# VectorE normalises the finished rows one by one between the first three column pairs of the next feed-forward tile

## The chip, the cores and the metric

The kernel runs on one core of a Trainium2 chip. A core has a matrix engine (TensorE, PE in the profile; its weight loads are PEld), VectorE (DVE), ScalarE (ACT), GpSimd (POOL) and SyncE (SP), which here issues nearly all transfers between memory and the core's SBUF. Each engine works through its own instructions in order and waits on semaphores that the others count up. The metric is the device time of one execution in microseconds; three runs of the kernel before gave 2698.82, 2701.76 and 2703.56 us.

## The reference, cut to what matters

One decoder layer on 2048 rows of 1024 numbers in float32: token mixing, cross-attention and a gated feed-forward part with a causal filter of three taps over the rows. Each of the three adds a normalised result to its input:

```
x = x + rms_norm(mix(rms_norm(x, g1)), g2)
x = x + rms_norm(cross_attention(rms_norm(x, g3)), g4)
h = rms_norm(x, g5)
u = causal_dwconv(h @ w_up, w_conv)          # w_up: 1024 x 5632, w_conv: 3 taps a column
gate, val = split(u)                         # 2816 columns each
y = (silu(gate) * val) @ w_down              # w_down: 2816 x 1024
x = x + rms_norm(y, g6)
```

The change concerns the last line of the attention and the feed-forward part: `x + rms_norm(y, g)`.

## The kernel before, in words

The rows are worked in four tiles of T = 512, each as four blocks of 128 rows (a block is called a row r below, 128 x 1024 numbers). The stages run one after the other: preparation, mixing (four tiles), attention (ATTN, four tiles), feed-forward (FFN, four tiles). In the FFN the first three tiles are a hardware loop (`Fori`) and the last is written out behind it.

**Split products.** A product in float32 is made from three products of rounded operands: each operand is a rounded high half and a remainder (low half). `products` (L1404) issues the three matmuls.

**Weight slots.** Weights come in slots of 128 x 1024 numbers (512 KB). An FFN tile has 66: 22 slots of `w_up` (two for each of eleven column pairs: one gate block and one value block of 128 columns), 11 slots of `w_down`, and the same again for the second half of the columns. A slot goes through these steps:

- SyncE loads it into one of four buffers `raw` (`load`, L469). The load of slot n waits until slot n-4 is split. SyncE runs ahead: at step i of a tile it issues the load of slot i + 10, beyond the tile's end those of the next tile.
- ScalarE rounds it into one of four buffers `pair` (`hi`, L632). It does so three slots ahead of the slot that it is about to take out of PSUM (`AHEAD`).
- GpSimd subtracts and so makes the low half (`lo`, L601).
- PE multiplies it: 24 matmuls of 512 columns (`column_slot`, L1414, for `w_up`).

**A column pair.** Slots 2n and 2n+1 give pair n. On ScalarE, for each of the two: `hi` of the slot three ahead, then a copy of the finished product out of PSUM (L935). Then VectorE filters both (two tensor_scalar at L1350, four multiply-adds at L1353), ScalarE applies the silu (L938), VectorE multiplies (L1358), ScalarE rounds (L940), VectorE makes the low half (L1106). ScalarE stands in order through all of it: `hi` of slot 2n+5 comes behind the rounding of pair n, and `hi(10)` stands between the copies of slots 6 and 7, the two of pair 3.

**The end of a tile.** When PE has the last `w_down` product of a tile, it goes on with slot 0 of the next one. Meanwhile ScalarE sums squares (L653), and VectorE runs `new_rows` (L1072): an inverse root on tiny operands, then for each row a scaling (L1081) and an addition to the tile's input `xt` (L1084, L1088), and counts up `x_new` when the last row is added. Only then does it turn to pair 0 of the next tile. The last tile of the attention ends in the same way ahead of the first FFN tile.

**SyncE at that place.** At the end of a tile's steps (`body`, L520), when the load of slot 9 of the next tile has been issued, comes `store_rows` (L535): wait for `x_new`, then store 2 MB of `xt`. Then, in the next tile's step 0, the load of slot 10, the wait for `x_new` again, the load of the gain (512 KB), and the 2 MB of the rows after (`xh`). Steps 1 and 2 load slots 11 and 12, then 2 MB for `xt`.

The whole text of the functions that the diff touches:

Of the kernel before, what the change touches and what calls it, by code (L numbers as in the profile page):

```python
# [28 lines left out]
ALU = mybir.AluOpType  # L29
# [35 lines left out]
def build(nc, x, mem, mem_norm, mix_pre_norm, mix_post_norm, w_in, pool_maps, pool_scale,  # L65
# [234 lines left out]
    with ExitStack() as ctx:  # L300
# [670 lines left out]
        @block.vector  # L971
        def _(ve):

            steps = Plan([STEPS_PREP, STEPS_MIX, STEPS_MIX, STEPS_MIX_LAST, STEPS_ATTN, STEPS_FFN], TILES)
            now = [PREP, 0, 0]

            def begin(p, t):
                now[:] = [p, t, 0]

            def step(ins):  # L980
                ins.then_inc(dve_step, 1)
                now[2] += 1

            def settle(back=0):

                ve.wait_ge(dve_step, steps.at(*now) - back)
# [5 lines left out]
            def end():  # L992
                assert now[2] == steps.per[now[0]], (now[0], now[2])
# [75 lines left out]
            for k in range(KD):  # L1069
                lo_item(PREP, 0, 2 * KD + 1 + k, item[PREP]["row", k], hT[:, 1, k, :], hT[:, 0, k, :], par_at["mix_pre"] + k)  # L1070

            def new_rows(p, t, y, by_row=False):  # L1072

                ve.wait_ge(act_step, squares.at(p, t, result_squares(p, t) + 8))
                two = ss.rearrange("p (r h) -> p r h", h=2)
                chain(nc.vector.tensor_tensor(rs, two[:, :, 0], two[:, :, 1], ALU.add))  # L1076
                rsqrt(rs, rs, D)
                ve.wait_ge(gain_in, step_tile.at(p, t, 1) * 16)
                ve.wait_ge(xt_in, step_tile.at(p, t, 1) * 16)
                for r in range(RB):  # L1080
                    step(nc.vector.scalar_tensor_tensor(y[:, r, :], y[:, r, :], rs[:, r:r + 1], gain[:, :], ALU.mult, ALU.mult))  # L1081
                    if r:
                        settle(1)
                        added = nc.vector.tensor_tensor(xt[:, r - 1, :], xt[:, r - 1, :], y[:, r - 1, :], ALU.add)  # L1084
                        if by_row:
                            added.then_inc(x_new, 1)
                settle()
                nc.vector.tensor_tensor(xt[:, RB - 1, :], xt[:, RB - 1, :], y[:, RB - 1, :], ALU.add).then_inc(x_new, 1)  # L1088
# [8 lines left out]
            def freed(p, t, i):  # L1097

                ve.wait_ge(col_free[bank_of(p, i)], uses_of(p, t, i) + 1)

            def lo_y(p, t, n, dst, hi, src):

                if p in MIXES:
                    n = MIX_HIS.index(("y", n))
                ve.wait_ge(hi_written, his.at(p, t, n) + 1)
                nc.vector.tensor_tensor(dst, src, hi.bitcast(F32), ALU.subtract).then_inc(lo_written, 1)  # L1106
# [167 lines left out]
            mix(MIX_LAST, 0)  # L1274


            def attn(t):
                begin(ATTN, t)

                def exps_done(half, r):  # L1280

                    if half:
                        ve.wait_ge(acc_free[r], acc.at(ATTN, t, S1_USE) + 2)
                    else:
                        freed(ATTN, t, S0_COL + r)

                def maxima(half):
                    for r in range(RB):
                        if r < RB - 1:
                            ve.wait_ge(acc_full, accf.at(ATTN, t, half * (RB - 1) + r) + 1)  # L1290
                        else:
                            slot_full(ve, ATTN, t, half * KD // 2 + KD // 2 - 1)
                        if half:

                            exps_done(0, r)
                        src = accb[r] if half else colb[bank_of(ATTN, S0_COL + r)]
                        chain(nc.vector.tensor_reduce(nmax[:, r, :], src[:, :].rearrange("p (h m) -> p h m", h=2), AXX, ALU.max))  # L1297
                        nc.vector.tensor_scalar(nmax[:, r, :], nmax[:, r, :], -SCALE, None, ALU.mult).then_inc(nmax_ready, 1)

                def normalise(half):  # L1300
                    for r in range(RB):
                        exps_done(half, r)
                        chain(nc.vector.reciprocal(rsum[:, r, :], esum[:, r, :]))
                        for e in range(2):
                            h = 2 * half + e
                            ins = nc.vector.tensor_scalar(prob[:, r, h * M:(h + 1) * M], prob[:, r, h * M:(h + 1) * M],  # L1306
                                                          rsum[:, r, e:e + 1], None, ALU.mult)
                        ins.then_inc(prob_ready, 1)

                maxima(0)  # L1310
                normalise(0)
                for k in range(4):
                    lo_item(ATTN, t, k, PROB_COL + k, act[:, 1, k, :], act[:, 0, k, :])
                maxima(1)
                normalise(1)
                for k in range(4, KD):
                    lo_acc(ATTN, t, k, k % RB, act[:, 1, k, :], act[:, 0, k, :])
                next_rows(ATTN, t)
                for k in range(KD):
                    lo_acc(ATTN, t, KD + k, k % RB, hT[:, 1, k, :], hT[:, 0, k, :], par_at[next_pre(ATTN, t)] + k)  # L1320
                new_rows(ATTN, t, xh)
                end()

            with ve.Fori(0, NT - 1) as t:
# [1 line left out]
            attn(NT - 1)  # L1326


            nc.vector.memset(halo[:, :, :], 0.0).then_inc(conv_ready, 1)
            ve.wait_ge(conv_ready, 1)  # L1330

            def ffn(t):
                begin(FFN, t)
                for q in range(2):
                    for j in range(GF):
                        n = q * GF + j
                        f = GF * q + j
                        u = uf[:, j % 2, :, :]
                        hs = halo.rearrange("p (g f) h -> p g f h", g=2)[:, :, f, :]

                        step(nc.vector.tensor_copy(u[:, :, 0:HS], hs))
                        freed(FFN, t, q * 2 * GF + 2 * j)
                        freed(FFN, t, q * 2 * GF + 2 * j + 1)
                        settle()
                        for k in (2, 0, 1):
                            for e in range(2):
                                base = par_at["ffn2"] if k == 2 else par_at["ffn01"] + k * 2 * KF
                                w = par[:, base + f + KF * e:base + f + KF * e + 1]
                                if k == 2:
                                    step(nc.vector.tensor_scalar(cv[:, e, :], u[:, e, k:k + T], w, None, ALU.mult))  # L1350
                                else:
                                    settle(1)
                                    step(nc.vector.scalar_tensor_tensor(cv[:, e, :], u[:, e, k:k + T], w, cv[:, e, :],  # L1353
                                                                        ALU.mult, ALU.add))
                        settle()
                        nc.vector.tensor_copy(hs, u[:, :, T:LS]).then_inc(conv_ready, 1)  # L1356
                        ve.wait_ge(silu_done, pairs.at(FFN, t, n) + 1)
                        nc.vector.tensor_tensor(cv[:, 1, :], cv[:, 1, :], cv[:, 0, :], ALU.mult).then_inc(y_ready, 1)  # L1358
                        lo_y(FFN, t, n, act[:, 1, j, :], act[:, 0, j, :], cv[:, 1, :])
                    if q == 0 and not isinstance(t, int):  # L1360
                        next_rows(FFN, t)
                    if q == 1:
                        if not isinstance(t, int):
                            for k in range(KD):
                                next_head(FFN, t, 2 * GF, 2 * KF, k)
                        for half in range(2):
                            for r in range(RB):
                                if half == 1 and r == RB - 1:
                                    slot_full(ve, FFN, t, 6 * GF - 1)
                                else:  # L1370
                                    ve.wait_ge(acc_full, accf.at(FFN, t, 7 + 4 * half + r) + 1)
                                part_ = y_ffn[:, r, half * T:(half + 1) * T]
                                nc.vector.tensor_tensor(part_, part_, accb[r][:, :], ALU.add).then_inc(acc_free[r], 1)  # L1373
                new_rows(FFN, t, y_ffn, by_row=isinstance(t, int))
                if isinstance(t, int):
                    return
                end()

            with ve.Fori(0, NT - 1) as t:
                ffn(t)  # L1380
# [284 lines left out]
            ffn(NT - 1)  # L1665


STEPS_PREP, STEPS_MIX, STEPS_MIX_LAST, STEPS_ATTN, STEPS_FFN = 159, 180, 82, 45, 183


# [22 lines left out]
```

## Time and profile before

| what | value |
|---|---|
| median of three runs | 2701.76 us |
| the profiled execution's own time | 2692.88 us |
| its span in the trace | 2691.1 us |
| mean granted clock of TensorE | 0.982 of full |
| PE busy | 2558.1 us (95%) |
| DVE, ACT, POOL busy | 1579.5, 966.0, 977.0 us |
| chain that ended last | PE 75%, DVE 12%, issue 6%, DMA 3% |

Times in a trace are microseconds from the start of the span. A line of a timeline has start, duration, engine, line of the kernel, operation, output and inputs, how many instructions were merged (x2), and in brackets how long the engine had been idle and what released it. "issue" is idle time for which the profile shows no cause.

### The profile page before, as it was taken

How to read it: one execution, taken by the hardware profiler on the slowest of the kernel's cores; microseconds unless marked ns; L12 is line 12 of the kernel's file. 1: busy time of each engine (PE TensorE's matmuls, PEld its weight loads, DVE VectorE, ACT ScalarE, POOL GpSimd, SP SyncE). 2: the span in 40 equal slices, each digit the busy share in tenths (PEclk: the TensorE clock that was granted, in tenths of full speed). 3: DMA queues.
4: the chain of work that ended last, by engine and by line, in shares of the span. 5: the costliest groups of instructions: out<-in, count | busy, mean ns of one | idle time of the engine just before them, and what ended most of it. 6: DMA issues, size and time to landing. Idle time of an engine off the chain costs nothing.

```text
span 2691.1 us, 33391 instructions
## 1 busy us (share of the span) xinstructions
PE 2558.1 (95%) x11713; PEld 2120.8 (79%) x11713; DVE 1579.5 (59%) x2446; ACT 966.0 (36%) x1565; POOL 977.0 (36%) x394
## 2 busy tenths in 40 slices
PE   5899899999998998999999999999999999999997
PEld 5777788878877787777888878888878888778886
DVE  4988888777736547447626456446276264562462
ACT  4233322232235444453433433333434334233332
POOL 4452400000023443334444444534444444345342
PEclk8989999999999999999999999999999999999999
DMA  7587585665834525435333244333353332443331
GB/s 245 156 295 291 191 300 182 237 255 204 312 125 172 188 82 182 159 100 184 98 109 92 83 139 151 110 93 95 88 188 95 109 94 82 133 127 108 92 94 63
DMA packets 318418, 410.59 MB, mean 153 GB/s; under 512 B 12585, under 2 KB 235070, under 8 KB 305470
## 3 DMA queue, kind: packets, MB, share of 16 engines
q1 hardware_dynamic: 309709, 396.62, 44.4%
q10 hardware_dynamic: 8560, 12.06, 1.3%
q8 instruction: 85, 1.39, 0.2%
q14 instruction: 64, 0.52, 0.1%
HBM read 343.62 MB, written 65.01 MB: 152 GB/s over the span
## 4 chain that ended last, share of the span: by engine, by line
PE 75%; DVE 12%; issue 6%; DMA 3%; ACT 2%; POOL 1%; SPq 0%; DVEq 0%; ACTq 0%; POOLq 0%
PE colb L1407 15%; PE colb L1408 14%; PE colb L1409 14%; PE accb L1407 10%; PE accb L1408 10%; PE accb L1409 10%; DVE arena L1143 2%; PE colb L1444 2%; DVE xh L1081 1%; POOL pair L601 1%; DVE arena L1306 1%; DVE xh L1011 1%; DVE small L1297 1%; DVE arena L1081 1%; DMA raw<-in_xattn_wq 1%
## 5 line engine op out<-in xcount | busy, mean ns | idle before, releaser
L601 POOL TENSOR_TENSOR pair<-raw,pair 128x1024 fp32r<-128x1024 f32 x387 | 976.1, 2537 | 1683.5 <-ACT pair L632 1683.1
L1407 PE MATMUL colb<-hT,pair 128*128 128x512 f32 x1952 | 766.8, 393 | 20.1 <-issue 15.0
L1408 PE MATMUL colb<-hT,pair 128*128 128x512 f32 x1952 | 763.5, 391 | 0.0
L1409 PE MATMUL colb<-hT,pair 128*128 128x512 f32 x1952 | 763.1, 391 | 0.0
L632 ACT ACTIVATE pair<-raw 128x1024 fp32r<-128x1024 f32 x387 | 405.9, 1054 | 555.1 <-PE accb L1409 316.5
L1350 DVE TENSOR_SCALAR arena<-arena,par 128x512 f32<-128x512 f32 x176 | 245.6, 1435 | 375.9 <-ACT arena L935 375.4
L1407 PE MATMUL accb<-pair,act 128*128 128x512 f32 x1120 | 440.7, 394 | 19.0 <-issue 8.0
L1407 PEld LDWEIGHTS colb<-hT,pair 128*128 128x128 f32 x1952 | 368.9, 189 | 104.1 <-issue 27.6
L1408 PE MATMUL accb<-pair,act 128*128 128x512 f32 x1120 | 437.8, 391 | 0.0
L1409 PE MATMUL accb<-pair,act 128*128 128x512 f32 x1120 | 437.7, 391 | 0.0
L1409 PEld LDWEIGHTS colb<-hT,pair 128*128 128x128 f32 x1952 | 368.7, 189 | 77.5
L1408 PEld LDWEIGHTS colb<-hT,pair 128*128 128x128 f32 x1952 | 369.1, 189 | 75.6
L1143 DVE SCALAR_TENSOR_TENSOR arena<-arena,par 128x512 f32<-128x512 f32 x348 | 272.6, 857 | 0.0
L1407 PEld LDWEIGHTS accb<-pair,act 128*128 128x128 f32 x1120 | 211.4, 189 | 69.0 <-issue 17.6
L938 ACT ACTIVATE arena<-arena 128x512 f32<-128x512 f32 x88 | 55.6, 632 | 550.9 <-DVE arena L1356 550.9
L1409 PEld LDWEIGHTS accb<-pair,act 128*128 128x128 f32 x1120 | 211.4, 189 | 44.4
L1408 PEld LDWEIGHTS accb<-pair,act 128*128 128x128 f32 x1120 | 211.4, 189 | 42.4
L1353 DVE SCALAR_TENSOR_TENSOR arena<-arena,par 128x512 f32<-128x512 f32 x352 | 240.0, 740 | 0.0
L1106 DVE TENSOR_TENSOR act<-arena,act 128x512 fp32r<-128x512 f32 x120 | 88.0, 733 | 88.4 <-ACT act L940 61.5
L935 ACT ACTIVATE arena<-colb 128x512 f32<-128x512 f32 x176 | 103.0, 585 | 58.6 <-PE colb L1409 58.5
L1076 DVE TENSOR_TENSOR small<-small 128x4 f32<-128x4 f32 x12 | 2.0, 164 | 190.3 <-ACT junk L653 190.3
L1373 DVE TENSOR_TENSOR arena<-arena,accb 128x512 f32<-128x512 f32 x32 | 21.8, 688 | 137.6 <-PE accb L1409 137.6
(150 smaller groups left out, 2390.0 us busy)
## 6 DMA issues: line engine op xcount, KB each, us to landing
raw<-in_ffn_w_up SPq DMA_DIRECT2D x176, 512.0 KB, 3.8
pair<-kept SPq DMA_DIRECT2D x75, 1024.0 KB, 4.9
raw<-in_ffn_w_down SPq DMA_DIRECT2D x176, 256.0 KB, 2.9
kept<-pair SPq DMA_DIRECT2D x25, 1024.0 KB, 6.1
raw<-att_a SPq DMA_DIRECT2D x64, 256.0 KB, 3.0
raw<-att_b SPq DMA_DIRECT2D x64, 256.0 KB, 5.0
raw<-in_w_in SPq DMA_DIRECT2D x17, 512.0 KB, 7.1
xh<-in_x SPq DMA_DIRECT2D x4, 2048.0 KB, 14.5
```

What stands on the lines that cost most here:

```text
L601: nc.gpsimd.tensor_tensor(pair[:, b, 1, :], raw[:, r, :], pair[:, b, 0, :].bitcast(F32), ALU.subtract).then_inc(lo_done, 1)
L632: nc.scalar.activation(pair[:, b, 0, :], raw[:, r, :], ACT.Copy).then_inc(hi_done, 1)
L935: nc.scalar.activation(uf[:, j % 2, e, HS:LS], colb[bank_of(FFN, c)][:, :], ACT.Copy)\
L938: nc.scalar.activation(cv[:, 0, :], cv[:, 0, :], ACT.Silu).then_inc(silu_done, 1)
L1081: step(nc.vector.scalar_tensor_tensor(y[:, r, :], y[:, r, :], rs[:, r:r + 1], gain[:, :], ALU.mult, ALU.mult))
L1106: nc.vector.tensor_tensor(dst, src, hi.bitcast(F32), ALU.subtract).then_inc(lo_written, 1)
L1143: step(nc.vector.scalar_tensor_tensor(sums[k % 2], src, w, sums[k % 2], ALU.mult, ALU.add))
L1350: step(nc.vector.tensor_scalar(cv[:, e, :], u[:, e, k:k + T], w, None, ALU.mult))
L1353: step(nc.vector.scalar_tensor_tensor(cv[:, e, :], u[:, e, k:k + T], w, cv[:, e, :], ALU.mult, ALU.add))
L1407: nc.tensor.matmul(dst, sh, mh, start=first, stop=False)
L1408: nc.tensor.matmul(dst, sh, ml, start=False, stop=False)
L1409: return nc.tensor.matmul(dst, sl, mh, start=False, stop=last)
```

## The change

`new_rows` gets an argument `between`: a function that is called ahead of rows 1, 2 and 3. At the end of the last attention tile and of the first three FFN tiles it is called with the next tile's column pairs 0, 1 and 2, so that VectorE's order becomes: scale row 0; pair 0; scale row 1, add row 0; pair 1; scale row 2, add row 1; pair 2; scale row 3, add row 2, add row 3, count up `x_new`. The tile that follows begins with pair 3. The body of a pair moves, word for word, into a function `ffn_pair(t, n)`; the memset of the filter's halo moves ahead of the last attention tile's `new_rows`. The counts of VectorE's steps (`STEPS_PAIR`) are adapted. The other engines' programs are unchanged.

```diff
-            def new_rows(p, t, y, by_row=False):
+            def new_rows(p, t, y, by_row=False, between=None):
                 ...
                 for r in range(RB):
+                    if between is not None and r:
+                        between(r - 1)
                     step(nc.vector.scalar_tensor_tensor(y[:, r, :], y[:, r, :], rs[:, r:r + 1], gain[:, :], ALU.mult, ALU.mult))
                     if r:
                         settle(1)
                 ...
+            def ffn_pair(t, n):
+                q, j = divmod(n, GF)
+                f = GF * q + j
                 ...
             # at the end of attn(t):
-                new_rows(ATTN, t, xh)
+                if isinstance(t, int):
+                    nc.vector.memset(halo[:, :, :], 0.0).then_inc(conv_ready, 1)
+                    ve.wait_ge(conv_ready, 1)
+                    new_rows(ATTN, t, xh, between=lambda n: ffn_pair(0, n))
+                else:
+                    new_rows(ATTN, t, xh)
                 ...
-            nc.vector.memset(halo[:, :, :], 0.0).then_inc(conv_ready, 1)
-            ve.wait_ge(conv_ready, 1)
             # in ffn(t):
-                    for j in range(GF):
-                        n = q * GF + j
-                        ...
+                    for j in range(0 if q else LEAD, GF):
+                        ffn_pair(t, q * GF + j)
                 ...
-                new_rows(FFN, t, y_ffn, by_row=isinstance(t, int))
                 if isinstance(t, int):
-                    return
-                end()
+                    new_rows(FFN, t, y_ffn, by_row=True)
+                else:
+                    new_rows(FFN, t, y_ffn, between=lambda n: ffn_pair(t + 1, n))
+                    end()
```

## Rows read from the trace of the kernel before

**Rows 1.** The page, busy time by engine.

```profile
PE 2558.1 (95%) x11713; PEld 2120.8 (79%) x11713; DVE 1579.5 (59%) x2446; ACT 966.0 (36%) x1565; POOL 977.0 (36%) x394
```

**Rows 2.** Waits of PE alone: releaser, total us, times, longest.

```profile
PE colb L1407 <- issue: 15.0, 4, 5.0
```

**Rows 3.** Timeline of ScalarE around the second feed-forward tile's head.

```profile
1564.54 1.06 ACT L632 ACTIVATE pair<-raw 128x1024 fp32r<-128x1024 f32 x1 [4.38 <-PE accb L1409]
1569.98 1.06 ACT L632 ACTIVATE pair<-raw 128x1024 fp32r<-128x1024 f32 x1 [4.38 <-PE accb L1409]
...
1581.05 0.60 ACT L935 ACTIVATE arena<-colb 128x512 f32<-128x512 f32 x1 [1.36 <-PE colb L1409]
...
1597.21 1.04 ACT L632 ACTIVATE pair<-raw 128x1024 fp32r<-128x1024 f32 x1
...
1620.86 1.05 ACT L632 ACTIVATE pair<-raw 128x1024 fp32r<-128x1024 f32 x1
```

**Rows 4.** Timeline of PE, the first matmul of slots 0 and 5 there.

```profile
1569.85 0.47 PE L1407 MATMUL colb<-hT,pair 128*128 128x512 f32 x1
...
1600.78 0.77 PE L1407 MATMUL colb<-hT,pair 128*128 128x512 f32 x1 [3.45 <-issue]
```

**Rows 5.** Stretches: us, busy PE, PEld, DVE, ACT, POOL, clock, DMA share, GB/s.

```profile
1604.00:1606.00 2.00, 2.00 (x6) 1.56 (x5) 2.00 (x4) 0.00 (x0) 0.00 (x0) 0.50 1.05 419
...
1600.80:1607.10 6.30, 6.30 (x15) 4.95 (x16) 5.57 (x8) 0.63 (x1) 2.39 (x1) 0.51 0.80 286
```

**Rows 6.** Timeline of GpSimd there, low halves of slots 3, 4 and 5, 6.

```profile
1578.34 6.45 POOL L601 TENSOR_TENSOR pair<-raw,pair 128x1024 fp32r<-128x1024 f32 x2 [4.82 <-ACT pair L632]
1598.33 4.86 POOL L601 TENSOR_TENSOR pair<-raw,pair 128x1024 fp32r<-128x1024 f32 x2 [13.55 <-ACT pair L632]
```

**Rows 7.** Timeline of VectorE there: rows, pair 0, first multiply-adds of pair 3.

```profile
1576.70 2.48 DVE L1081 SCALAR_TENSOR_TENSOR arena<-arena,small,gain 128x1024 f32<-128x1024 f32 x2 [0.21 <-DVE small L1005]
1579.10 3.43 DVE L1084 TENSOR_TENSOR xt<-xt,arena 128x1024 f32<-128x1024 f32 x1
...
1589.26 1.21 DVE L1088 TENSOR_TENSOR xt<-xt,arena 128x1024 f32<-128x1024 f32 x1
...
1592.32 2.73 DVE L1353 SCALAR_TENSOR_TENSOR arena<-arena,par 128x512 f32<-128x512 f32 x4
...
1597.34 0.69 DVE L1106 TENSOR_TENSOR act<-arena,act 128x512 fp32r<-128x512 f32 x1 [0.70 <-ACT act L940]
...
1625.71 2.73 DVE L1353 SCALAR_TENSOR_TENSOR arena<-arena,par 128x512 f32<-128x512 f32 x4
```

**Rows 8.** Timeline of SyncE there: loads of slots 9, 10, 11 and the store.

```profile
1600.71 0.37 SPq L469 DMA_DIRECT2D raw<-in_ffn_w_up  x1
1601.25 0.45 SPq L538 DMA_DIRECT2D out_x<-xt  x1
1603.22 0.37 SPq L469 DMA_DIRECT2D raw<-in_ffn_w_up  x1
...
1611.83 0.37 SPq L469 DMA_DIRECT2D raw<-in_ffn_w_up  x1
```

**Rows 9.** Transfers of slots 9, 10, 11 there; last figure: us to landing.

```profile
raw<-in_ffn_w_up SPq DMA_DIRECT2D x1, 512.0 KB, 4.1
...
raw<-in_ffn_w_up SPq DMA_DIRECT2D x1, 512.0 KB, 9.2
...
raw<-in_ffn_w_up SPq DMA_DIRECT2D x1, 512.0 KB, 10.1
```

**Rows 10.** Timeline of VectorE at the first feed-forward tile's head.

```profile
1205.38 0.16 DVE L1076 TENSOR_TENSOR small<-small 128x4 f32<-128x4 f32 x1 [26.37 <-ACT junk L653]
...
1221.52 0.13 DVE L1329 MEMSET arena<- 128x88 f32 x1
...
1256.32 2.73 DVE L1353 SCALAR_TENSOR_TENSOR arena<-arena,par 128x512 f32<-128x512 f32 x4
```

**Rows 11.** Timeline of ScalarE there: the copy of slot 1.

```profile
1210.10 0.60 ACT L935 ACTIVATE arena<-colb 128x512 f32<-128x512 f32 x1 [0.95 <-PE colb L1409]
```

More of the change, by code:

```diff
@@ L972, in _ @@
         def _(ve):
-            steps = Plan([STEPS_PREP, STEPS_MIX, STEPS_MIX, STEPS_MIX_LAST, STEPS_ATTN, STEPS_FFN], TILES)
+            LEAD = 3
+            steps = Plan([STEPS_PREP, STEPS_MIX, STEPS_MIX, STEPS_MIX_LAST, STEPS_ATTN, STEPS_ATTN + LEAD * STEPS_PAIR, STEPS_FFN],
+                         TILES[:ATTN] + [NT - 1, 1, NT])
             now = [PREP, 0, 0]
             def begin(p, t):
-                now[:] = [p, t, 0]
+                final = p == ATTN and isinstance(t, int)
+                now[:] = [p + (final or p == FFN), 0 if final else t, 0]
             def step(ins):
@@ L1274, in _ @@
             mix(MIX_LAST, 0)
+            def ffn_pair(t, n):
+                q, j = divmod(n, GF)
+                f = GF * q + j
+                u = uf[:, j % 2, :, :]
+                hs = halo.rearrange("p (g f) h -> p g f h", g=2)[:, :, f, :]
+                step(nc.vector.tensor_copy(u[:, :, 0:HS], hs))
+                freed(FFN, t, q * 2 * GF + 2 * j)
+                freed(FFN, t, q * 2 * GF + 2 * j + 1)
+                settle()
+                for k in (2, 0, 1):
+                    for e in range(2):
+                        base = par_at["ffn2"] if k == 2 else par_at["ffn01"] + k * 2 * KF
+                        w = par[:, base + f + KF * e:base + f + KF * e + 1]
+                        if k == 2:
+                            step(nc.vector.tensor_scalar(cv[:, e, :], u[:, e, k:k + T], w, None, ALU.mult))
+                        else:
+                            settle(1)
+                            step(nc.vector.scalar_tensor_tensor(cv[:, e, :], u[:, e, k:k + T], w, cv[:, e, :],
+                                                                ALU.mult, ALU.add))
+                settle()
+                nc.vector.tensor_copy(hs, u[:, :, T:LS]).then_inc(conv_ready, 1)
+                ve.wait_ge(silu_done, pairs.at(FFN, t, n) + 1)
+                nc.vector.tensor_tensor(cv[:, 1, :], cv[:, 1, :], cv[:, 0, :], ALU.mult).then_inc(y_ready, 1)
+                lo_y(FFN, t, n, act[:, 1, j, :], act[:, 0, j, :], cv[:, 1, :])
             def attn(t):
@@ L1334, in ffn @@
                 for q in range(2):
-                    for j in range(GF):
-                        n = q * GF + j
[L1337 to L1359, printed above, removed]
+                    for j in range(0 if q else LEAD, GF):
+                        ffn_pair(t, q * GF + j)
                     if q == 0 and not isinstance(t, int):
@@ L1373, in ffn @@
                                 nc.vector.tensor_tensor(part_, part_, accb[r][:, :], ALU.add).then_inc(acc_free[r], 1)
-                new_rows(FFN, t, y_ffn, by_row=isinstance(t, int))
                 if isinstance(t, int):
-                    return
-                end()
+                    new_rows(FFN, t, y_ffn, by_row=True)
+                else:
+                    new_rows(FFN, t, y_ffn, between=lambda n: ffn_pair(t + 1, n))
+                    end()
             with ve.Fori(0, NT - 1) as t:
@@ L1665, in _ @@
             ffn(NT - 1)
+STEPS_PAIR = 7
 STEPS_PREP, STEPS_MIX, STEPS_MIX_LAST, STEPS_ATTN, STEPS_FFN = 159, 180, 82, 45, 183
```

## The prediction

> **What bounds the kernel now.** I read the page's table of engines first: PE is busy 2558.1 us, 95% of the span, DVE 59% and POOL 36% [rows 1]. A kernel like that gains only from holes in PE, so next the table of waits, PE alone: the largest entry in the feed-forward part is a matmul that waited four times, 15.0 us together, at most 5.0, for "issue", so for nothing that the view can name [rows 2]. The timeline puts these holes at the head of each of the four feed-forward tiles. I take the second tile as the example and call S = 1569.8 us the start of its first matmul. One weight slot takes 5.44 us: the splits of ScalarE, each released by PE, stand 1564.54 to 1569.98 apart [rows 3]. PE does slots 0 to 4 and stops until 1600.78 [rows 4], while by 5.44 a slot it could have begun slot 5 at S+27.2 = 1597.0. Slot 5 waits for its split: ScalarE asks for it (hi(5)) only behind the silu and the rounding of pair 0, at 1597.21 [rows 3], and GpSimd makes its low half from 1598.33 [rows 6]. Pair 0 was late because VectorE first normalised four rows and began pair 0's multiply-adds at 1592.32 [rows 7]. In the 6.3 us behind that hole the granted clock is 0.51 [rows 5], the lower level, 1.2 GHz.
>
> After that another loop sets the pace. The first multiply-add of pair 0 stands at 1592.32 and of pair 3 at 1625.71 [rows 7]: 33.4 for three pairs, 11.13 each, above the 10.88 that PE needs for two slots. The loop is VectorE's filter, silu, product, rounding, split, GpSimd's two subtractions, and again the filter, which can't start while GpSimd runs. So up to the end of the first group of eleven pairs PE follows the pairs, and **the start of pair 3's multiply-adds** is the time to compare: S+55.9 now.
>
> **The change part by part.** (a) Pair 0 moves ahead of rows 1 to 3. Row 0 ends about 1577.9 (two rows took 2.48 from 1576.70 [rows 7]); the copy of slot 1 starts at 1581.05 and takes 0.60 [rows 3]. GpSimd's two subtractions stretched to 6.45 from 1578.34 because rows ran against them [rows 6]; undisturbed they are 4.8, until 1583.1. The two tensor_scalar take 0.8, so the multiply-adds start at 1583.9 instead of 1592.3. From that start it is 5.7 to the end of the pair (1592.32 to 1597.34 + 0.69) and 6.0 to GpSimd's next subtraction (1598.33) [rows 6, 7]. Slot 5 is split by 1593.3, 3.7 us ahead of PE: the hole at slot 5 closes, in all four tiles.
>
> (b) Three rows now stand between pairs. A row's scaling or addition is 1.2 us, but 3.43 where GpSimd was at work (1579.10) [rows 7]: the two take turns, operation by operation. Pair 0 ends 1589.6. Row 1 scaled to 1590.9, subtraction to 1593.3, row 0 added to 1594.5, subtraction to 1596.9, multiply-adds of pair 1 at 1597.7, its end 1603.4. The same steps take pair 2 from 1611.4 to 1617.1. Then row 3 scaled 1.2, one subtraction 2.4, two additions 2.4: **the tile's rows are finished at 1623.1, S+53.3**, where they were finished at 1589.26 + 1.21 = 1590.5 [rows 7]. Slot 9's split ends 1620.8, PE wants it at S+49.0 = 1618.8: a hole of 2 us. Bounds: without any turn-taking pair 2 would end 1612.9 and the rows 1616.5; with one more subtraction of 2.4 in the way, 1625.5.
>
> (c) What waits for the finished rows is SyncE, whose queue of transfers is in program order: load of slot 9, wait for the rows, store of 2 MB, **load of slot 10**, gain, next tile's xh and xt, slots 11 and 12 among them. Before, the wait was over when SyncE came to it: it issued slot 9's load at 1600.71 (released by GpSimd), the store at 1601.25 and slot 10's load at 1603.22 [rows 8]. Now slot 9's load goes out about 1593 and SyncE stands until 1623.1. No other instruction on that queue can pass.
>
> Slot 10's load is asked for by ScalarE's hi(10), and the copy of slot 7, which pair 3 needs, stands behind hi(10) on ScalarE. Before, it was needed at 1620.86 [rows 3] and had landed at 1603.22 + 9.2 = 1612.4 [rows 8, 9]: 8.5 us of cover. Now the cover is gone. The landing: 11.2 us behind the store's issue, of which the load of slot 9, issued 0.54 ahead of the store, took about 1.25 of the queue (0.52 MB at the 0.42 MB per us of [rows 5]); slot 9 no longer stands there, so 10 us: 1633.1. Bounds: 4.5 if the load passed the store (0.5 behind it, and about 4 as slot 9's [rows 9]), 11.5 with the gain's bytes mixed in. Then the split 1.1, GpSimd 2.4, the tensor_scalar 0.8: multiply-adds of pair 3 at 1637.5, **S+67.7 instead of S+55.9, 12 us later**. PE ends slot 9 at 1626.2 and starts slot 10 at 1636.7: a hole of 10 to 11. The lower clock after it costs nothing more, since slot 10, 3 us slower, is still over when slot 11's split comes (1637.5 + 6.0 + 2.4 = 1645.9).
>
> One rule to weigh. A load landed 9.2 after its issue behind 2 MB, so I price the queue by rows [rows 9]. The Trainium skill, "DMA: Bandwidth & Descriptors", section "Where 436 GB/s comes from", gives a ceiling of 435 GB/s, by which 2.6 MB need 6.0 us, and with the 2.0 us of fixed cost of its section on the anatomy of one DMA 8 us; by it the loss would be 10 a tile, 40 in all.
>
> (d) Loads behind that. Slot 11 stands behind slot 10, gain and xh: before, its load was issued at 1611.83 [rows 8] and landed 10.1 later [rows 9], 20.7 after the store; without slot 9 ahead 19.4 after it, 1642.5, and hi(11) asks at 1642.4. I price it at nothing, at most 3 us a tile.
>
> (e) The head of the first feed-forward tile follows the last attention tile, with the same order. There the copy of slot 1 is at 1210.10 [rows 11] and pair 3's multiply-adds at 1256.32 [rows 10], 46.2 apart, against 44.7 in the example; the same steps give rows finished at 1253.8 and pair 3 at 1268.2: 12 again. The third and fourth heads repeat the second; the fourth has no xh load.
>
> (f) Free: the memset of the halo, 0.13 us [rows 10], moves under VectorE's wait of 26.37 us for the squares [rows 10]; without that cover it costs its 0.13 once. The number of instructions stays; a fetch of moved code could cost or save VectorE up to 1 us a tile, and I take nothing. The tail behind the last tile is unchanged.
>
> Sum: four heads, each 12 later: 2692.9 (the profiled execution's own time) + 48 = 2741. The median of the runs shown is 2701.8, 8.9 above that execution, so I name 2750. That holes of 3 to 5 us close is inside the 12, not an extra.
>
> **Rivals.** A: *the store is in nobody's way*. Decided at SyncE's wait: if slot 10 lands before ScalarE wants it (pair 2's rounding, about 1617), the rows must be finished by 1607, or the load must not stand behind them. Then pair 3 starts when VectorE has added row 3, 1623.1 + 0.8 = 1623.9 against 1625.7: 1.8 saved a tile, 7 in all, 2695. For it: the four holes are real and close [rows 2]. Against: the program order of SyncE, and pair 2 can't end before slot 5 is done, S+32.6 plus 8. B: *the turn-taking is smaller, or the load passes the store's data*: rows finished at 1616.5 or landing in 4.5: 6 us less a tile, 24 in all, 2726. Against: the 9.2 of a load behind a store where others take about 4 [rows 9]. C: *the loads of slots 11 to 13 are late as well*, behind 5.5 MB: 3 to 5 more a tile, 2766. For: the load issued 10.6 us after the store still took 10.1 [rows 8, 9]. D: *nothing measurable*: the delay shrinks to 1 a tile because slot 10 comes at the earliest that (b) and (c) allow together, 2706.
>
> **How the numbers follow.** Forecast 0.70, C 0.13, B 0.09, A 0.05, D 0.03. The range reaches into B and C: 2724 to 2768. A difference under 0.2% (5.4 us) can't be told from none here; A is just beyond it, D within: faster 0.04, same 0.04, slower 0.92.
>
> **What would show it.** Right: VectorE's pair 0 about 8 us earlier in each tile and rows scattered among pairs; no hole at slot 5; SyncE's store some 53 us behind S instead of 31.5; a PE hole of some 10 us ahead of slot 10, four times, released by a split whose ScalarE instruction waited for a DMA into raw. Wrong: slot 10's load issued ahead of the store; pair 3's multiply-adds less than 5 us later than S+56; or a second loss elsewhere, in the row slots or in attention.

## The result, and the profile after

| | before | after |
|---|---|---|
| median of three runs (from, to) | 2701.76 us (2698.82, 2703.56) | 2740.51 us (2739.84, 2740.79) |
| ratio after / before, 95% interval | | 1.0149 [1.0132, 1.0166] |
| profiled execution, its span | 2692.88, 2691.1 us | 2740.79, 2739.0 us |
| mean granted clock | 0.982 | 0.977 |

The change costs 38.8 us. The page after, engines (busy us, share of the span, instructions), against [rows 1]: PE is busy only 11 us longer in a span that is 48 us longer, so most of the loss is idle time.

```profile
PE 2569.5 (94%) x11713; PEld 2123.6 (78%) x11713; DVE 1599.2 (58%) x2446; ACT 966.7 (35%) x1565; POOL 986.2 (36%) x394
```

**One measure for all kernels.** The span also holds what lies ahead of the feed-forward part. In the ten traces of this case the tiny addition that opens `new_rows` of the last attention tile stands between 1205.4 [rows 10] and 1217.2 us, although the work ahead of it is the same. So I take the feed-forward part from that addition to the same one in the last tile. After, VectorE:

```profile
1212.50 0.16 DVE L1079 TENSOR_TENSOR small<-small 128x4 f32<-128x4 f32 x1 [26.36 <-ACT junk L653]
...
2723.51 0.16 DVE L1079 TENSOR_TENSOR small<-small 128x4 f32<-128x4 f32 x1 [1.19 <-ACT junk L653]
```

Before, its last one:

```profile
2675.88 0.16 DVE L1076 TENSOR_TENSOR small<-small 128x4 f32<-128x4 f32 x1 [1.19 <-ACT junk L653]
```

The part took 1470.50 us before (2675.88 - 1205.38) and takes 1511.01 after: **40.5 more, by heads 10.3, 9.9, 10.1 and 10.2** (a head is the start of a feed-forward tile; from one of these additions to the next there is one head). The other 7.4 of the two spans lie outside it.

**The waits of PE in that part** (releaser, total us, times, longest). Where there were 15.0 us in four holes [rows 2], there are now:

```profile
PE colb L1420 <- POOL pair L601: 29.6, 3, 9.9
PE colb L1420 <- issue: 17.2, 9, 9.7
```

The table of all waits has, for ScalarE's roundings in the same four places:

```profile
ACT pair L632 <- DMA raw<-in_ffn_w_up: 58.8, 4, 14.7
```

In the first of these views the fourth hole of that size, 9.7 us, stands under "issue". Four times, 14.7 us each: a rounding waits for one weight load, and GpSimd and PE wait behind it. The second head (S = 1587.24 now) shows the whole path. VectorE:

```profile
1601.12 2.73 DVE L1301 SCALAR_TENSOR_TENSOR arena<-arena,par 128x512 f32<-128x512 f32 x4
...
1606.75 1.28 DVE L1086 SCALAR_TENSOR_TENSOR arena<-arena,small,gain 128x1024 f32<-128x1024 f32 x1
1607.94 3.43 DVE L1089 TENSOR_TENSOR xt<-xt,arena 128x1024 f32<-128x1024 f32 x1
1611.29 2.35 DVE L1289 COPY arena<-arena 128x4 f32<-128x4 f32 x1
...
1614.48 2.73 DVE L1301 SCALAR_TENSOR_TENSOR arena<-arena,par 128x512 f32<-128x512 f32 x4
...
1627.84 2.73 DVE L1301 SCALAR_TENSOR_TENSOR arena<-arena,par 128x512 f32<-128x512 f32 x4
...
1638.01 1.21 DVE L1093 TENSOR_TENSOR xt<-xt,arena 128x1024 f32<-128x1024 f32 x1
...
1650.75 2.41 DVE L1298 TENSOR_SCALAR arena<-arena,par 128x512 f32<-128x512 f32 x2 [11.45 <-ACT arena L935]
1653.08 2.73 DVE L1301 SCALAR_TENSOR_TENSOR arena<-arena,par 128x512 f32<-128x512 f32 x4
```

L1301 are the multiply-adds of pairs 0, 1, 2 and 3. Pair 0 starts at S+13.9 (before S+22.5 [rows 4, 7]), two more follow 13.36 apart, the last row is added by 1639.22 = S+52.0 (before 1590.47 = S+20.6), and pair 3 starts at S+65.8 (before S+55.9). SyncE (start, duration) and, below it, its transfers (KB, us to landing):

```profile
1639.25 0.39 SPq L538 DMA_DIRECT2D out_x<-xt  x1
1640.14 0.37 SPq L469 DMA_DIRECT2D raw<-in_ffn_w_up  x1
```

```profile
out_x<-xt SPq DMA_DIRECT2D x1, 2048.0 KB, 8.0
raw<-in_ffn_w_up SPq DMA_DIRECT2D x1, 512.0 KB, 8.8
```

The store goes out 0.03 us after the last row, slot 10's load 0.9 behind it, and that load lands at 1640.14 + 8.8 = 1648.94. ScalarE, GpSimd and PE take it up at once:

```profile
1649.00 1.06 ACT L632 ACTIVATE pair<-raw 128x1024 fp32r<-128x1024 f32 x1 [14.73 <-DMA raw<-in_ffn_w_up]
```

```profile
1650.14 2.34 POOL L601 TENSOR_TENSOR pair<-raw,pair 128x1024 fp32r<-128x1024 f32 x1 [13.14 <-ACT pair L632]
```

```profile
1652.71 0.79 PE L1420 MATMUL colb<-hT,pair 128*128 128x512 f32 x1 [9.93 <-POOL pair L601]
...
1661.58 0.47 PE L1420 MATMUL colb<-hT,pair 128*128 128x512 f32 x1 [0.31 <-issue]
```

Slot 10 starts behind a hole of 9.93 us. Slot 11, the second line, waits 0.31: no rounding waits for any other load.

### The profile page after: what moved, and what is told of

Same layout as the page of the kernel before. It is cut to its first block, busy times and chain, and to the rows that moved or that the text cites. A ratio compares the mean times of both kernels' runs of the same rounds, so it can differ in the third digit from the quotient of the medians.

```text
span 2739.0 us, 33383 instructions
## 1 busy us (share of the span) xinstructions
PE 2569.5 (94%) x11713; PEld 2123.6 (78%) x11713; DVE 1599.2 (58%) x2446; ACT 966.7 (35%) x1565; POOL 986.2 (36%) x394
## 4 chain that ended last, share of the span: by engine, by line
PE 39%; issue 34%; POOL 17%; DVE 5%; DMA 3%; ACT 1%; SPq 1%; POOLq 0%; DVEq 0%; ACTq 0%
POOL pair L601 17%; PE colb L1420 8%; PE colb L1422 8%; PE colb L1421 8%; PE accb L1420 5%; PE accb L1422 5%; PE accb L1421 5%; DVE arena L1148 2%; PE colb L1457 1%; DMA raw<-in_xattn_wo 1%; DMA raw<-in_xattn_wq 1%; DMA raw<-in_w_in 1%; DMA x_mixed<-xt 0%; DMA raw<-in_ffn_w_up 0%; DVE arena L1086 0%
## 5 line engine op out<-in xcount | busy, mean ns | idle before, releaser
L1298 DVE TENSOR_SCALAR arena<-arena,par 128x512 f32<-128x512 f32 x176 | 227.3, 1332 | 401.6 <-ACT arena L935 400.9
L1301 DVE SCALAR_TENSOR_TENSOR arena<-arena,par 128x512 f32<-128x512 f32 x352 | 240.2, 742 | 0.0
```

## The experiments

My theory T: the loss comes from the late count of `x_new` alone, through SyncE's order (wait, store, slot 10's load). Its rivals are that the rows between the pairs cost the time themselves, by taking turns with GpSimd; that any delay of the signal costs in proportion; and that the closed hole is a gain which something else hides. All runs are beside runs of the kernel before on the same chip; "ratio" is to those.

**1. The late signal without the change.** The kernel before; only the counting up of `x_new` is moved behind pair 2 of the next tile.

```diff
-  nc.vector.tensor_tensor(xt[:, RB-1, :], ...).then_inc(x_new, 1)
+  nc.vector.tensor_tensor(xt[:, RB-1, :], ...).then_inc(x_new if done is None else done, 1)   # done: rows_done
   ...                                    # in ffn(t), behind pair n
+  if n == 2:
+      ve.wait_ge(rows_done, t + 1)
+      ve.sem_inc(x_new, 1)
```

> The kernel before with VectorE's order as it was (rows, then pairs); only the signal that the rows are finished is counted up after pair 2 of the next tile, at S+50 instead of S+21 (S: first matmul of the tile). Theory T (SyncE's program order: store and slot 10's load stand behind the signal): from the signal to pair 3's multiply-adds the changed kernel took 13.9 us (1639.2 to 1653.1), so S+64.3 against S+55.9, 8.4 later a head, 34 in all: 2736 us, with PE holes ahead of slot 10. Rival R (the rows between the pairs lengthen VectorE's own chain, 13.4 us a pair against 11.15): nothing is between the pairs here, so 2702, no change.

Measured 2732.42 us, ratio 1.0108 [1.0093, 1.0124]; the feed-forward part 1501.55, 31.0 more. The rows stand where they stood before and nothing is between the pairs. Its second head, VectorE (last row added, pair 2, pair 3), SyncE and ScalarE:

```profile
1605.23 1.21 DVE L1089 TENSOR_TENSOR xt<-xt,arena 128x1024 f32<-128x1024 f32 x1
...
1630.49 2.73 DVE L1354 SCALAR_TENSOR_TENSOR arena<-arena,par 128x512 f32<-128x512 f32 x4
...
1649.47 2.73 DVE L1354 SCALAR_TENSOR_TENSOR arena<-arena,par 128x512 f32<-128x512 f32 x4
```

```profile
1635.66 0.39 SPq L539 DMA_DIRECT2D out_x<-xt  x1
1636.56 0.37 SPq L470 DMA_DIRECT2D raw<-in_ffn_w_up  x1
```

```profile
1645.39 1.06 ACT L633 ACTIVATE pair<-raw 128x1024 fp32r<-128x1024 f32 x1 [8.48 <-DMA raw<-in_ffn_w_up]
```

The store, 29 us behind rows that were long finished, brings a wait of ScalarE at the same place. From the store to pair 3 it is 13.81 us here and 13.83 in the change: the same path. T holds, and the rows between the pairs aren't needed for the loss: it is 7.8 us a head, where I expected 8.4. The change loses 9.5 us more in the four heads; its store goes out at S+52.0, this one's at S+49.5 (S = 1586.20), and 2.5 us a head is 10.

**2. The same with the signal one pair earlier** (`n == 1`).

> As the kernel before with the late signal, but counted up after pair 1 instead of pair 2 of the next tile: S+39 instead of S+50. Theory T says that a wait costs nothing until the cover is used up: slot 10 lands 9.7 us after the signal, S+49, and ScalarE asks for it at S+51; slot 11 lands at S+59 and is asked for at S+61. So 2701 within 3, no change. If instead the loss grew with the delay of the signal from its start (rival: any store late in the tile disturbs the loads), some 60% of the 31 us that the signal after pair 2 cost in the feed-forward part: 2720.

Measured 2698.85, ratio 1.0003 [0.9991, 1.0015]; the part 1470.41. Second head (S = 1581.78), SyncE's store and slot 10's load, and ScalarE's rounding of slot 10:

```profile
1620.06 0.39 SPq L539 DMA_DIRECT2D out_x<-xt  x1
1620.95 0.37 SPq L470 DMA_DIRECT2D raw<-in_ffn_w_up  x1
```

```profile
1632.37 1.05 ACT L633 ACTIVATE pair<-raw 128x1024 fp32r<-128x1024 f32 x1
```

The load landed 9.2 us after its issue, at 1630.15, and the rounding came 2.2 us later without a wait. One pair earlier, some 11 us, and nothing is lost; so the cost begins between the two signals, which is where the cover of slot 10's load ends, and the rival in which delay costs in proportion falls.

**3. Slots 10 to 12 ahead of the wait.** The change, with SyncE issuing three loads more before it comes to the wait and the store.

```diff
-  load(p, t, i + LOAD_AHEAD, last)
+  load(p, t, i + LOAD_AHEAD + (EXTRA if p == FFN else 0), last)          # EXTRA = 3
   ...                                    # behind the last attention tile's steps
+  for e in range(EXTRA):
+      load(p, t, SLOTS[p] + LOAD_AHEAD + e, last)
```

> The changed kernel with the loads of slots 10, 11 and 12 of the next feed-forward tile issued ahead of the wait and the store (three loads more ahead, in the feed-forward tiles alone). T: nothing that pairs 3 and 4 need stands behind the store; pair 3's multiply-adds begin 1.1 us after the rows are finished, S+53.1 against S+55.9 before: 2.8 us gained a head, 11 in all: 2691. Rival R: the chain is as long as in the changed kernel, 2740, or at least above before.

Measured 2698.82, ratio 0.9991 [0.9981, 1.0001]; the part 1468.99: **the whole loss is gone**, though the rows still stand between the pairs. But of the 11 us of gain that I expected behind it only 1.5 came. PE's waits there, to hold against [rows 2], and VectorE's last row and pair 3 in the second head:

```profile
PE colb L1424 <- issue: 13.2, 10, 2.6
```

```profile
1628.97 3.42 DVE L1097 TENSOR_TENSOR xt<-xt,arena 128x1024 f32<-128x1024 f32 x1
...
1633.30 2.73 DVE L1305 SCALAR_TENSOR_TENSOR arena<-arena,par 128x512 f32<-128x512 f32 x4
```

Four holes of up to 5.0 us became ten of up to 2.6, 13.2 together. The last addition takes 3.42 instead of 1.21, since slot 10 is now there and GpSimd subtracts at the same time; pair 3 starts 54.8 us behind S (1578.51 there), where it was S+55.9. The turn-taking takes back most of what the earlier pair 0 gave. In the three heads that load `xh`, ScalarE also waits 0.8 to 1.1 us for slot 14's load, which now stands behind those 2 MB; no run here separates the two. So the rival with the rows is right about this: they cost, but by about as much as the closed hole returns.

**4. Control: the same three loads in the kernel before.**

> Control: the kernel before with the same three loads ahead. T: slot 10's load had 8.5 us of cover, so more changes nothing: 2702 within 3. If loads ahead help by themselves, below 2697, and what the third kernel gains is not the change's.

Measured 2701.57, ratio 0.9999 [0.9988, 1.0009]; the part 1470.48. The earlier loads are worth nothing by themselves, so in 3 they only took away the wait for slot 10.

**5. Slot 10's load between wait and store.** The change, with the load issued behind the wait but ahead of the store. All later loads of the feed-forward tiles move one step up with it: slot 11 to step 0, slot 12 to step 1.

```diff
-  load(p, t, i + LOAD_AHEAD, last)
+  if p != FFN or i + 1 < SLOTS[p] or last:
+      load(p, t, i + LOAD_AHEAD + (1 if p == FFN else 0), last)
   ...                                    # behind the tile's steps
-  store_rows(p, t, tile_of(p, t))
+  load(p, t, SLOTS[p] + LOAD_AHEAD, last, after=step_tile.at(p, t, 2))   # waits for x_new, then loads
+  sp.dma_start(rows(target[p], tile_of(p, t)), xt[:, :, :]).then_inc(x_stored, 16)
```

> The changed kernel; SyncE still waits for the finished rows, but then issues slot 10's load first and the 2 MB store behind it. T splits into waiting and queueing: the load lands 4.3 us after its issue instead of 9.7 after the signal, so 5.4 less a head, 21 less than the changed kernel: 2719. If only the wait counts and not the store's bytes: 2740, as the changed kernel. Rival R: 2740 too.

Measured 2736.74, ratio 1.0121 [1.0106, 1.0137]; the part 1504.76, heads +10.3, +9.1, +10.0, +4.9. I had expected 2719. ScalarE in the second head:

```profile
1648.61 1.06 ACT L641 ACTIVATE pair<-raw 128x1024 fp32r<-128x1024 f32 x1 [9.23 <-DMA raw<-in_ffn_w_up]
...
1664.01 1.06 ACT L641 ACTIVATE pair<-raw 128x1024 fp32r<-128x1024 f32 x1 [4.91 <-DMA raw<-in_ffn_w_up]
```

Slot 10 waits 9.23 instead of 14.73, 5.5 less, as I expected, but now slot 12 waits 4.91. SyncE had issued its load (the first of the x2 below; the second is slot 13's) behind the 2 MB of the next rows, and it landed 12.2 us later:

```profile
1644.81 0.53 SPq L584 DMA_DIRECT2D out_x<-xt  x1
...
1651.25 0.38 SPq L571 DMA_DIRECT2D xh<-x_attended  x1
1651.74 6.24 SPq L473 DMA_DIRECT2D raw<-in_ffn_w_up  x2
```

The time gained at slot 10 is handed on to the next load behind 2 MB. The last head has no `xh` load; slot 12 waits 0.22 there, against 4.9 to 6.2 in the other three, and it alone kept its gain. That is my rival C's mechanism, at slot 12. The change itself doesn't show it; I take it that its longer hole at slot 10 gives slot 12 the time, which no run here shows.

**6. Only pair 0 among the rows** (row 0 is scaled, then comes pair 0, then the rest of the rows in one go, then pair 1).

```diff
-  LEAD = 3
+  LEAD = 1
   ...
-  if between is not None and r:
+  if between is not None and 0 < r <= LEAD:
```

> The changed kernel with one pair instead of three between the rows (pair 0 behind row 0's scaling, then all other rows, then pair 1). Rows are finished at S+33, so SyncE's cover is whole. Pair 0 is as early as in the changed kernel, so the hole at slot 5 closes. T, with VectorE and GpSimd taking turns: pair 1's multiply-adds at S+33.6, pair 3's at S+55.9, as before: 2701 within 3, the hole moved from slot 5 to slot 7. Rival (closing the hole at slot 5 is itself the gain): 15 us of holes less: 2686.

Measured 2699.18, ratio 1.0002 [0.9993, 1.0012]; the part 1470.63. The store goes out at S+32.0 (1604.56, S = 1572.61), inside the cover. VectorE's pairs 0 and 3, then PE's slot 7, second head:

```profile
1586.34 2.73 DVE L1301 SCALAR_TENSOR_TENSOR arena<-arena,par 128x512 f32<-128x512 f32 x4
...
1628.73 2.73 DVE L1301 SCALAR_TENSOR_TENSOR arena<-arena,par 128x512 f32<-128x512 f32 x4
```

```profile
1614.96 0.77 PE L1420 MATMUL colb<-hT,pair 128*128 128x512 f32 x1 [3.99 <-issue]
```

Pair 0 is 8.7 us earlier, the hole at slot 5 is gone, and one of 3.99 stands at slot 7; pair 3 starts at S+56.1, as before. The hole moved to behind the rows that are left, and the rival in which closing it is itself the gain (2686 expected) falls here.

**7. All rows behind the eleven pairs.** FFN tiles 1 to 3: inverse root at the head, then the next tile's first eleven pairs, then the rows. SyncE stores at step 22 of the next tile instead of ahead of slot 10, and loads `xh` without waiting for it; the first head's rows stay where they were before.

```diff
   rsqrt(rs, rs, D)
   ...
+  if between is not None:
+      for n in range(GF):                # next tile's pairs 0 to 10
+          between(n)
   for r in range(RB):
       step(nc.vector.scalar_tensor_tensor(y[:, r, :], ...))
```

> The rows of feed-forward tiles 1 to 3 are normalised behind all eleven pairs of the next tile's first half, where PE works on w_down and VectorE is free; SyncE's store, gain and xt go with them to steps 22 and 24, xh's load no longer waits for the rows; the first feed-forward tile is as before. If the pairs' chain with the rows in it (VectorE and GpSimd taking turns) is what holds PE at the head, three tiles of four lose their 5.8 us (369.4 us a tile against 66 slots x 5.44 + 8 x 0.44 us of transposes): 17 in all, 2684. If the rows only move the loss to the second half of the tile, or the late store again hits a load: 2701 or above.

Measured 2699.93, ratio 0.9998 [0.9986, 1.001]; the part 1471.47. No hole at the three heads that have it, but a new wait of PE:

```profile
PE accb L1454 <- ACT arena L989: 13.6, 3, 4.8
```

VectorE's first and last row operations and ScalarE's copy of the `w_down` product, second head:

```profile
1711.66 4.63 DVE L1118 SCALAR_TENSOR_TENSOR arena<-arena,small,gain 128x1024 f32<-128x1024 f32 x2
...
1732.87 1.21 DVE L1125 TENSOR_TENSOR xt<-xt,arena 128x1024 f32<-128x1024 f32 x1
```

```profile
1734.11 2.06 ACT L989 ACTIVATE arena<-accb 128x512 f32<-128x512 f32 x4 [5.78 <-DVE xt L1125]
```

The eight operations need 22.4 us in turns with GpSimd, and the copy, which overwrites the old rows, waits for the last of them. The gain was lost to a wait that I hadn't looked for. (The 5.8 us a tile of the expectation doesn't come out of the sum beside it, which gives 6.9.)

**8. As 7, with rows 0 and 1 scaled at the head,** so that six operations are left behind the pairs.

```diff
   if between is not None:
+      for r in range(2):
+          step(nc.vector.scalar_tensor_tensor(y[:, r, :], ...))
       for n in range(GF):
           between(n)
+      nc.vector.tensor_tensor(xt[:, 0, :], xt[:, 0, :], y[:, 0, :], ALU.add)
-  for r in range(RB):
+  for r in range(2, RB):
```

> As the kernel with the rows behind all eleven pairs, but rows 0 and 1 are scaled at the head, where VectorE waits for the copy of slot 1 anyway; the other six row instructions stay behind the pairs. In the kernel without this the rows were finished 5.8 us after ScalarE wanted to copy the first half's sums, and PE stood 4.8 us at that place in three tiles, at the lower clock afterwards. Two row instructions that took 4.63 together there are gone, and with them a turn of GpSimd's: finished 4.6 to 5.8 us earlier, so PE stands 0 to 0.5 there. Pair 0 starts 0.9 later (S+14.9), which leaves 3.9 us of PE's lead at slot 5 and about 1 at the last pair. Theory (the rows' time between pairs is what holds PE at the head): 5.8 less a tile in three tiles, the feed-forward part 1453 instead of 1470.5, the median 2684 against 2701. If rows cost the same wherever VectorE does them: 2700, as the kernel without this.

Measured **2681.87 us** (2675.82 to 2685.17; the kernel before beside it 2698.06), **ratio 0.9933 [0.992, 0.9946]**: faster than both kernels. The part takes 1454.17, 16.3 less: 0.2 in the first head and 5.6, 5.7 and 4.9 in the three that have it. PE's waits there:

```profile
PE colb L1459 <- issue: 4.9, 1, 4.9
PE accb L1459 <- ACT arena L989: 2.3, 3, 0.9
```

The whole part as one stretch (us, busy PE, PEld, DVE, ACT, POOL, clock, DMA share, GB/s), this kernel and then the one before:

```profile
1211.50:2665.70 1454.20, 1444.95 (x6405) 1194.42 (x6403) 786.30 (x1069) 528.99 (x763) 652.17 (x261) 1.00 0.36 111
```

```profile
1205.40:2675.90 1470.50, 1453.13 (x6405) 1196.96 (x6403) 749.42 (x1070) 529.13 (x763) 638.88 (x261) 0.99 0.36 110
```

PE's idle time falls from 17.4 to 9.3 us, and its busy time by 8.2 for the same 6405 matmuls. Slot 5 starts at S+27.2 = 1602.9 in the second head (S = 1575.72), and the clock there is the full one:

```profile
1600.00:1607.00 7.00, 7.00 (x33) 5.79 (x32) 5.57 (x8) 1.60 (x3) 1.47 (x1) 1.00 0.86 274
```

The 6.3 us at 0.51 behind the hole [rows 5] are gone with the hole: they held 15 matmuls, which take about half as long at the full clock. So a closed hole here returns its length, as far as no new wait takes it back, and about half of the slow stretch behind it: 8.2 us of busy time in three heads, 2.7 each. Run 7 differs from this one by two scalings and the turn that goes with them, and gained nothing; so what 8 gains hangs on the rows being finished before the copy wants them.

## Why the prediction was right, step by step

The forecast was 2750, measured 2740.5; the mechanism, the place and the sign are those of the runs. That the sum of 2741 for the profiled execution meets the 2740.8 of the profiled execution after is luck: of the 47.9 us between the two only 40.5 lie in the four heads, where 48 were forecast, and 7.4 come from outside, where nothing was.

- **(a) Pair 0 earlier**, forecast S+14.1, measured S+13.9; the hole at slot 5 closed in all four heads. That it is no gain as long as the rows stay among the first pairs, experiment 6 shows: it comes back at slot 7.
- **(b) Rows between pairs**, forecast finished at S+53.3, measured S+52.0. The pairs are 13.36 apart and not 13.75. The 2-us hole at slot 9 was there, 2.25 in the first head and 0.4 to 0.9 in the others.
- **(c) SyncE and slot 10**, shown by 1 (the late signal suffices) and 3 (loads ahead of the wait, no loss). Forecast from the last row to pair 3: 14.4 us, measured 13.9 (1639.22 to 1653.08), the landing 9.7 after the signal and not 10. Together with (b) this is the term that was mis-sized: 12 us a head forecast, **10.1 measured**, 40.5 and not 48 in all. In the second head 1.3 us of the difference come from (a) and (b), 0.5 from here. The measured landing lies above the 8 us which the sentence on the Trainium skill's "DMA: Bandwidth & Descriptors", section "Where 436 GB/s comes from", would give, and the measurement decides. The Trainium skill, same page, section "Anatomy of one DMA — SWDGE (gpsimd) path", states the 2.0 us in that sum for transfers that GpSimd issues, and these are SyncE's; the ceiling of 435 GB/s was not passed in [rows 5] (419). That the sum of 40 fits the total is chance, since most of the difference came from (b). That the lower clock costs nothing held: slot 10 ran 8.9 us (1652.71 to 1661.58) where one takes 5.44, and PE was through with it 0.31 before slot 11 began.
- **(d) The loads behind**, priced at nothing: right in the change, where only slot 10's rounding waited, four times. But the margin is small: in the second head slot 11's load, issued at 1644.97, landed 12.3 us later, at 1657.27, and ScalarE took it at 1657.96. In 5 such a margin is gone.
- **(e) The first head** lost 10.3, as the others. **(f)** shows nowhere as a loss: before and after, VectorE waits 26.4 us at that place.

Of the rivals, A (7 us of gain if the store stood in nobody's way) was tried by 3 and came to 1.5: it left out that the last row's addition meets GpSimd's subtraction of slot 10, and that slot 14's load is then 0.8 to 1.1 late in three heads. B's landing ahead of the store's data didn't happen, C shows only in 5, and D's 1 us a head was 10.1. The median moved 38.8 and the part 40.5; the difference is within what the work ahead of that part varies from one execution to the next, whose cause no run here looked for.

## What to carry to other kernels

Before moving a signal, list what stands behind its waiter in an in-order queue and how long each of these is covered: here a signal behind pair 1 was free, and behind pair 2, some 11 us later, it cost 7.8 us a head. Loading ahead of the wait repaired it; reordering behind the wait handed most of the loss to the next transfer. Work that two engines do in turns should leave the stage where these two set the pace, as in 8, but the buffer that it holds then has a new waiter, which 7 found. In 8 the rows were done in time for that waiter, and the kernel gained 0.7%.

## What was not expected of the hardware

VectorE waited out a whole GpSimd subtraction even with a tiny operation. The copy of 128 x 4 numbers at 1611.29 above took 2.35 us, as long as one of GpSimd's subtractions, and ended at 1613.64, within 0.02 us of the two that follow below. The same copy in front of pair 0, with GpSimd idle, took 0.16:

```profile
1595.31 0.16 DVE L1289 COPY arena<-arena 128x4 f32<-128x4 f32 x1
```

The subtractions are stretched too, second head after, GpSimd:

```profile
1607.13 6.49 POOL L601 TENSOR_TENSOR pair<-raw,pair 128x1024 fp32r<-128x1024 f32 x2 [6.62 <-ACT pair L632]
```

Two took 6.49 us, against 4.86 for two in [rows 6] and 2.34 for the one at 1650.14: 1.6 to 1.8 more in a stretch in which VectorE's row operations ran.
